# Shifted copies of the causal filter issued by GpSimd, and the filter's diagonal blocks built behind the first input tiles

## The chip, the core and the metric

The kernel runs on one core of one Trainium2 chip. The metric is the device time of one execution in microseconds (us). The engines of the core run their own instruction streams and meet at semaphores: TensorE (PE in the profile, its weight loads PEld), VectorE (DVE), ScalarE (ACT), GpSimd (POOL) and SyncE (SP), which here only issues DMAs.

## The reference, cut to what matters

Two transformer-like blocks of two layers each work on 256 tokens of width 1024, all in float32. The change touches the first layer alone, whose mixer is a gated causal depthwise filter over 31 taps:

```python
def conformer_conv(h, w_in, b_in, dw, dw_b, ln_g, ln_b, w_out, b_out):
    d = h.shape[-1]
    a, g = jnp.split(h @ w_in + b_in, 2, axis=-1)
    u = a * jax.nn.sigmoid(g)
    u = lax.conv_general_dilated(
        u, dw[:, None, :].astype(u.dtype), window_strides=(1,),
        padding=((CONV_WIDTH - 1, 0),),
        dimension_numbers=('NWC', 'WIO', 'NWC'),
        feature_group_count=d) + dw_b
    u = jax.nn.silu(layer_norm(u, ln_g, ln_b))
    return u @ w_out + b_out
```

What follows it (an MLP, attention, a second MLP, and the two mixers of the second block) is one long sequence of matrix products with weights that are read once from memory.

## The kernel before, in words

Features lie on the 128 partitions, in 8 tiles of 128, and the 256 tokens along the free axis. All weights are cut into 138 *units* of 128 x 2048 floats (8 contraction tiles by 256 output columns), and the modulation matrices into 72 chunks of the same 1 MB. `STREAM` is the fixed order of these 210 pieces, and SP loads them one after the other into `raw`, a ring of four slots (L459 to L462). Before piece n is loaded SP waits on `unit_consumed` until piece n - 4 has been used.

A weight unit is used in three steps. ACT rounds it to `w_hi` (L510), DVE subtracts to get `w_lo` and releases the slot (L843), and PE multiplies three times per tile (L1385 to L1387), high by high, and the two mixed terms. `w_hi` and `w_lo` are double buffers, so ACT can round unit w only when unit w - 2 is done on PE. A modulation chunk is used by DVE alone, in two dot products over 1024 elements (L875 in this layer).

Around the filter PE's order is written out by hand. The first eight units are four pairs: `conv_a` j and `conv_g` j make the channels of tiles 2j and 2j + 1, so unit 1 completes pair 0, unit 3 pair 1, unit 5 pair 2 and unit 7 pair 3. PE runs units 0 to 3, then the filter's part 0 (`conv(0)`), units 4 and 5, `conv(1)` and its sums, units 6 and 7, `conv(2)`, sums, `conv(3)`, sums. A pair is drained by ACT (the gate's tanh) and DVE (L990, L994), which write `U`, two units after PE has made it or, for unit 7, at the boundary. Drained pair j is what the shifted copies of part j read.

`conv(j)` (L1364 to L1377) is 64 small products over 32 output channels for each of two tiles. It needs two things. One is `DG[j]`, 64 diagonal blocks of 32 columns, which POOL builds in one tensor_tensor of 128 x 2048 (L813) and announces on `diag_ready`; blocks 0 and 3 lie in `C`, block 1 in `V`, block 2 in `HT`. The other is `U4`, four copies of each of four channel groups, shifted by 0 to 3 tokens: 16 DMAs from `V` to `FH` (parts 0 and 2) or `FL` (parts 1 and 3), 71 KB each, announced on `u_shifted` when all 16 have landed. `conv_summed` counts finished parts. After part 3 the layer norm needs the sums over all channels, so the work that follows the filter starts when `conv(3)` is done, and unit 8 (`conv_out`) behind that.

SP issues these copies inside its stream loop (L463 to L472): after piece `SHIFT_AT[j]` it waits until pair j is drained (for j of 2 and 3 also until part j - 2 is summed) and issues the 16 DMAs before it goes on to the next piece. POOL has little to do in this layer: it negates 16 numbers (L806), builds blocks 0 and 1 as soon as the parameters are there, block 2 when the first normalized input tiles are complete (`acts_lo` at 8, since `HT` is in use until then), and block 3 when part 0 is summed.

Of the kernel before, what the change touches and what calls it, by code (L numbers as in the profile page):

```python
# [34 lines left out]
RING = 4  # L35
SPLITS = 2
PAIRS = 3
HEADS = 16
# [3 lines left out]
SHIFTS = 4  # L42
STEPS = 8
CHANS = P // SHIFTS
REACH = T + SHIFTS * (STEPS - 1)
# [9 lines left out]
ALU = mybir.AluOpType  # L55
# [69 lines left out]
WHERE = []  # L125
# [6 lines left out]
    STREAM.append(("w", s))  # L132
NS = len(STREAM)
LAST_CHUNK = {c[1]: n for n, c in enumerate(STREAM) if c[0] == "mod"}
SHIFT_AT = [WHERE[s] + RING for s in (3, 5, 7, 8)]
BLOCK_2 = VEC[2, 0, 0]
COND_2_AT = STREAM.index(("mod", BLOCK_2, 0))
COND_2_UNIT = STREAM[COND_2_AT + 1][1]
# [16 lines left out]
DRAINED = []  # L155
# [19 lines left out]
SET = [KT * i for i in range(12)]  # L175
# [45 lines left out]
def head_of(k, off):  # L221

    return 4 * (2 * (k // 4) + off) + k % 4


def build(nc, stream, cols_in, cond_in, const_in, x_in, ctx_in, ws_in, bs_in, out):
    with ExitStack() as ctx:
        def sb(name, shape, dt=F32):
            return ctx.enter_context(nc.sbuf_tensor(name, shape, dt))

        def sem(name):
            return ctx.enter_context(nc.semaphore(name))
# [24 lines left out]
        neg_sink = sb("neg_sink", [P, HEADS])  # L257
# [37 lines left out]
        def cl(name, i=0, n=1):  # L295
            return col[:, COLS[name] + i:COLS[name] + i + n]


        U = V[:, 0:KT * (T + PAD)].rearrange("p (k t) -> p k t", k=KT)
# [37 lines left out]
        U4 = [m[:, 0:2 * SHIFTS * REACH].bitcast(F32).rearrange("p (i g x) -> p i g x", i=2, g=SHIFTS)  # L337
              for m in (FH, FL)]
# [6 lines left out]
        params_loaded = sem("params_loaded")  # L345
# [24 lines left out]
        acts_lo = sem("acts_lo")  # L370
        x_updated = sem("x_updated")
        drained = {"act": sem("drained_act"), "dve": sem("drained_dve"), "x": x_updated}
# [3 lines left out]
        u_shifted = [sem(f"u_shifted{b}") for b in range(2)]  # L376
        conv_summed = sem("conv_summed")
# [43 lines left out]
        sink_negated = sem("sink_negated")  # L421
# [32 lines left out]
        @block.sync  # L454
        def _(sp):
            sp.dma_start(cond[:, 0, :], cond_in[:, 0, :]).then_inc(cond_loaded, 16)
            sp.dma_start(col[:, :], cols_in).then_inc(params_loaded, 16)
            sp.dma_start(con[:, :], const_in[:, 0:RESIDENT]).then_inc(params_loaded, 16)
            for n in range(NS):  # L459
                if n >= RING:  # L460
                    sp.wait_ge(unit_consumed, n - RING + 1)
                sp.dma_start(raw[:, n % RING, :], stream[n]).then_inc(slot_loaded[n % RING], 16)  # L462
                if n in SHIFT_AT:  # L463
                    j = SHIFT_AT.index(n)
                    sp.wait_ge(drained["dve"], DRAINED[2 * j + 1][1])
                    if j >= 2:
                        sp.wait_ge(conv_summed, j - 1)
                    for a in range(SHIFTS):
                        for g in range(SHIFTS):
                            sp.dma_start(U4[j % 2][CHANS * a:CHANS * (a + 1), :, g, :],  # L470
                                         U[CHANS * g:CHANS * (g + 1), 2 * j:2 * j + 2, a:a + REACH])\
                                .then_inc(u_shifted[j % 2], 16)  # L472
                if n == 1:
                    sp.dma_start(X[:, :, :], x_in).then_inc(x_loaded, 16)
                if n == COND_2_AT:
                    sp.wait_ge(mod_step, MOD_DONE[BLOCK_2 - 1])
                    sp.dma_start(cond[:, :, :], cond_in[:, 1:3, :]).then_inc(cond_loaded, 16)
                if n == WHERE[MLP1 + RING]:
                    sp.wait_ge(acts_lo, SET[5])
                    sp.dma_start(C[:, :, :], ctx_in).then_inc(ctx_loaded, 16)  # L480
                if n == WHERE[CONV_OUT]:
                    sp.dma_start(WS[:, :, :], ws_in).then_inc(params_loaded, 16)
                    sp.dma_start(BS[:, :, :], bs_in).then_inc(params_loaded, 16)
                    for dst, name in ((alibi, "alibi"), (by_head, "by_head"), (spread, "spread")):
                        rows_, width = dst.shape
                        sp.dma_start(dst, const_in[0:rows_, CONST[name]:CONST[name] + width])\
                            .then_inc(params_loaded, 16)
                if n == WHERE[MIX_B + 4]:
                    sp.wait_ge(g_lo, 8)
                    sp.dma_start(SM[:, :, :].rearrange("p a b -> p (a b)"),  # L490
                                 const_in[:, CONST["window"]:CONST["cos"]]).then_inc(tables_loaded, 16)
                    sp.dma_start(WS[:, 0:4, :].rearrange("p a b -> p (a b)"),
                                 const_in[:, CONST["cos"]:NCONST]).then_inc(tables_loaded, 16)
            for k in range(0, KT, 2):
                sp.wait_ge(h_final, k + 2)
                sp.dma_start(out[:, k:k + 2, :], H[:, k:k + 2, :]).then_inc(out_stored, 16)
            sp.wait_ge(out_stored, 16 * (KT // 2))
# [3 lines left out]
        def _(act):  # L501
# [17 lines left out]
            def rstd(n):  # L519

                _, var, rs, _ = stat_rows(n)
                nc.scalar.preload_act_table(ACT.Sqrt)
                act.wait_ge(var_prep, 2 * (n + 1))
                A(rs, var, ACT.Sqrt).then_inc(rstd_ready, 1)
# [269 lines left out]
        @block.gpsimd  # L794
        def _(pool):
            scale = nc.gpsimd.tensor_scalar

            def set_sink(p):

                for off in range(2):  # L800
                    h = head_of(p // 2, off)
                    scale(S2[off][:, p % 3, 512:513], cl("sink", h), -1.0, None, ALU.mult)\
                        .then_inc(sink_set, 1)

            pool.wait_ge(params_loaded, 32)
            scale(neg_sink[:, :], cl("sink", 0, HEADS), -1.0, None, ALU.mult).then_inc(sink_negated, 1)  # L806
            for j in range(4):
                if j == 2:
                    pool.wait_ge(acts_lo, SET[1])
                if j == 3:  # L810
                    pool.wait_ge(conv_summed, 1)
                taps = cl("conv_dw", DIAGS * j, DIAGS)
                nc.gpsimd.tensor_tensor(DG[j], block_mask.unsqueeze(1).broadcast_to([P, DIAGS, CHANS]),  # L813
                                        taps.unsqueeze(2).broadcast_to([P, DIAGS, CHANS]), ALU.mult)\
                    .then_inc(diag_ready, 1)
            for p in range(KT):
                pool.wait_ge(alibi_inverse, p + 1)
                for t, (a, c) in enumerate(((0, P), (P, 3 * P))):
                    m = S1[1][:, p % 3, a:c]
                    scale(m, m, sm[:, p % 3, 10 + t:11 + t], None, ALU.mult).then_inc(alibi_scaled_pool, 1)  # L820
            pool.wait_ge(acts_lo, SET[10])
            pool.wait_ge(mod_step, MOD_DONE[-1])
            for p in range(3):
                set_sink(p)
            for p in range(HEADS):
                pool.wait_ge(pair_inverse, p + 1)
                m = S2[1][:, p % 3, 0:512]
                scale(m, m, sm[:, p % 3, 5:6], None, ALU.mult).then_inc(scaled_pool, 1)
                if p + 3 < HEADS:
                    set_sink(p + 3)  # L830
# [3 lines left out]
        def _(dve):  # L834
# [96 lines left out]
            def centre(n, src):  # L931

                m = LN_INDEX[n]
                mu, _, _, bank = stat_rows(n)
                dve.wait_ge(stat_done, MEAN_DONE[n])
                ts(mu, bank[:, T:2 * T], 1.0 / D, None, ALU.mult).then_inc(mean_ready, 1)
                dve.wait_ge(mean_ready, m + 1)
                for k in range(KT):
                    tt(src[:, k, :], src[:, k, :], mu, ALU.subtract).then_inc(centred, 1)
# [846 lines left out]
```

## Time and profile before

| | us |
|---|---|
| device time, median of 3 runs | 1316.63 |
| lowest and highest of them | 1315.44, 1320.04 |
| the profiled execution, device time | 1318.21 |
| the profiled execution, span of the trace | 1316.4 |

Times in rows are from the start of the span of the profiled execution. In a timeline row the first number is the start, the second the time from the start of the first to the end of the last of a group, then engine, line, operation, `out<-in` by names, and the count; brackets hold the idle time before it and who ended it. `SPq` is SP's queue of DMA issues: its duration is that of issuing, not of the transfer. Names in rows are those of the memory, so the copies are `FH<-V` and `FL<-V`, and the weight unit is `w_hi<-raw`. In windows the columns are the stretch, its length, busy time of each engine with the number of instructions, the clock that TensorE was granted as a share of its full speed, the busy share of the 16 DMA engines and the rate.

### The profile page before, as it was taken

Reading aid. Unit: us, or ns where it says so; the run is one execution under the profiler, and the core shown is the slowest. Engines: PE = TensorE matmul, PEld = TensorE weight load, DVE = VectorE, ACT = ScalarE, POOL = GpSimd, SP = SyncE. Lnnn points to the kernel's source line nnn. Section 1 sums busy time; section 2 is a strip of 40 time slices with the busy share of each in tenths; the row PEclk is TensorE's granted clock in tenths of the full one; section 3 lists DMA queues with packets and bytes.
Section 4 is the critical chain, followed back from the end, with each engine's and each line's share of the span. In section 5 each row is a group of like instructions: output and inputs, shape, how many; then the busy total and the mean of one; then the engine's idle time right before and its main releaser. Section 6 shows DMA issues by size and latency. Waiting matters only on the chain.

```text
span 1316.4 us, 20373 instructions
## 1 busy us (share of the span) xinstructions
PE 1190.1 (90%) x8654; PEld 1082.0 (82%) x8654; DVE 892.2 (68%) x1318; ACT 545.4 (41%) x713; POOL 65.2 (5%) x73
## 2 busy tenths in 40 slices
PE   1777779999989988879999999999999999899896
PEld 1765579999979877779999999988888888788676
DVE  8773487777777664777886865675866763785645
ACT  2412455554445355463545532322212221554762
POOL 2110000000000012000000000000000000000540
PEclk8788899999999989899999999999999999999899
DMA  9679175777776650466665444333343333141000
GB/s 355 237 255 319 41 256 211 270 269 273 267 278 266 216 190 13 165 244 236 251 244 210 175 180 145 125 132 124 146 164 134 133 128 120 66 158 65 1 1 33
DMA packets 37787, 233.62 MB, mean 177 GB/s; under 512 B 4656, under 2 KB 9008, under 8 KB 10432
## 3 DMA queue, kind: packets, MB, share of 16 engines
q1 hardware_dynamic: 37696, 232.32, 48.4%
q8 instruction: 68, 1.11, 0.3%
q14 instruction: 23, 0.19, 0.0%
HBM read 226.60 MB, written 1.05 MB: 173 GB/s over the span
## 4 chain that ended last, share of the span: by engine, by line
PE 73%; DVE 12%; ACT 6%; issue 3%; SPq 2%; DMA 2%; POOL 0%; ACTq 0%; DVEq 0%
PE prod L1385 22%; PE prod L1386 21%; PE prod L1387 21%; ACT w_hi L510 3%; DVE w_lo L843 3%; SPq L470 2%; PE misc L1342 2%; DVE raw L875 2%; DMA raw<-stream 2%; PE misc L1489 1%; PE prod L1574 1%; DVE rows L947 1%; PE prod L1373 1%; DVE rows L869 1%; PE misc L1586 1%
## 5 line engine op out<-in xcount | busy, mean ns | idle before, releaser
L843 DVE TENSOR_TENSOR w_lo<-raw,w_hi 128x2048 fp32r<-128x2048 f32 x138 | 318.5, 2308 | 298.9 <-ACT w_hi L510 298.8
L510 ACT ACTIVATE w_hi<-raw 128x2048 fp32r<-128x2048 f32 x138 | 264.2, 1914 | 532.5 <-PE prod L1387 499.9
L1385 PE MATMUL prod<-XH,w_hi 128*128 128x256 f32 (+1 forms) x1360 | 427.5, 314 | 58.7 <-DVE XL L962 39.6
L1386 PE MATMUL prod<-XL,w_hi 128*128 128x256 f32 (+1 forms) x1360 | 421.8, 310 | 0.0
L1387 PE MATMUL prod<-XH,w_lo 128*128 128x256 f32 (+1 forms) x1360 | 421.1, 310 | 0.0
L1385 PEld LDWEIGHTS prod<-XH,w_hi 128*128 128x128 f32 x1360 | 267.5, 197 | 75.5 <-issue 52.0
L1386 PEld LDWEIGHTS prod<-XL,w_hi 128*128 128x128 f32 x1360 | 268.1, 197 | 11.3 <-issue 0.7
L1387 PEld LDWEIGHTS prod<-XH,w_lo 128*128 128x128 f32 x1360 | 267.6, 197 | 10.8
L1385 PE MATMUL prod<-FH,w_hi 128*128 128x256 f32 (+1 forms) x640 | 195.4, 305 | 1.2 <-DVE w_lo L843 1.2
L1387 PE MATMUL prod<-FH,w_lo 128*128 128x256 f32 (+1 forms) x640 | 194.7, 304 | 0.0
L1386 PE MATMUL prod<-FL,w_hi 128*128 128x256 f32 (+1 forms) x640 | 194.7, 304 | 0.0
L1385 PEld LDWEIGHTS prod<-FH,w_hi 128*128 128x128 f32 x640 | 122.3, 191 | 6.6 <-DVE w_lo L843 1.6
L1386 PEld LDWEIGHTS prod<-FL,w_hi 128*128 128x128 f32 x640 | 122.3, 191 | 5.0
L1387 PEld LDWEIGHTS prod<-FH,w_lo 128*128 128x128 f32 x640 | 122.3, 191 | 4.9
L875 DVE CUSTOM_DVE_ANT_0 raw<-raw,cond 128x1024 f32<-128x1024 f32 x96 | 119.6, 1290 | 3.5 <-DMA raw<-stream 3.4
L1385 PE MATMUL prod<-w_hi,XH 128*128 128x256 f32 x352 | 100.9, 287 | 0.4 <-DVE XL L975 0.4
L1386 PE MATMUL prod<-w_lo,XH 128*128 128x256 f32 x352 | 99.6, 283 | 0.0
L1387 PE MATMUL prod<-w_hi,XL 128*128 128x256 f32 x352 | 99.6, 283 | 0.0
L1385 PEld LDWEIGHTS prod<-w_hi,XH 128*128 128x128 f32 x352 | 67.5, 192 | 2.5 <-issue 1.9
L1386 PEld LDWEIGHTS prod<-w_lo,XH 128*128 128x128 f32 x352 | 67.5, 192 | 0.5 <-issue 0.5
L1387 PEld LDWEIGHTS prod<-w_hi,XL 128*128 128x128 f32 x352 | 67.5, 192 | 0.0
L872 DVE CUSTOM_DVE_ANT_0 raw<-raw,cond 128x1024 f32<-128x1024 f32 x48 | 58.8, 1225 | 1.7
(224 smaller groups left out, 1181.1 us busy)
## 6 DMA issues: line engine op xcount, KB each, us to landing
raw<-stream SPq DMA_DIRECT2D x210, 1024.0 KB, 4.8
FH<-V SPq DMA_DIRECT2D x32, 71.0 KB, 3.6
FL<-V SPq DMA_DIRECT2D x32, 71.0 KB, 2.9
X<-x_features SPq DMA_DIRECT2D x1, 1024.0 KB, 11.2
C<-ctx_features SPq DMA_DIRECT2D x1, 1024.0 KB, 7.1
cond<-cond_rows SPq DMA_DIRECT2D x1, 1024.0 KB, 5.4
out_features<-HT SPq DMA_DIRECT2D x4, 256.0 KB, 2.1
cond<-cond_rows SPq DMA_DIRECT2D x1, 512.0 KB, 3.7
```

Source lines behind the costliest of these rows:

```text
L470: sp.dma_start(U4[j % 2][CHANS * a:CHANS * (a + 1), :, g, :], U[CHANS * g:CHANS * (g + 1), 2 * j:2 * j + 2, a:a + REACH])\
L510: A(w_hi[:, w % SPLITS, :, :].rearrange("p k c -> p (k c)"), raw[:, n % RING, :], ACT.Copy).then_inc(weight_hi, 1)
L843: tt(w_lo[:, w % SPLITS, :, :].rearrange("p k c -> p (k c)"), raw[:, n % RING, :], w_hi[:, w % SPLITS, :, :].rearrange("p k c -> p (k c)") ...
L869: vec.tensor_tensor_reduce(scrap, w, cond[:, 0, :], 1.0, 0.0, ALU.mult, ALU.add, got[:, 0, k:k + 1]).then_inc(dot_done, 1)
L872: ins = vec.tensor_tensor_reduce(w, w, cond[:, 1, :], 1.0, 0.0, ALU.mult, ALU.add, got[:, 1, k:k + 1])
L875: ins = vec.tensor_tensor_reduce(w, w, cond[:, 0, :], 1.0, 0.0, ALU.mult, ALU.add, got[:, 0, k:k + 1])
L947: vec.reciprocal(var, var).then_inc(var_prep, 1)
L1342: ins = mm(misc[:, bank, c:c + T], ones, src[:, k, :], start=(k == 0), stop=(k == KT - 1), skip_group_check=True)
L1373: ins = mm(conv_bank(j)[CHANS * g:CHANS * (g + 1), i, :], DG[j][:, SHIFTS * (STEPS * i + q) + g, :], U4[j % 2][:, i, g, SHIFTS * q:SHIFTS ...
L1385: mm(out, lhs_hi, rhs_hi, start=start, stop=False)
L1386: mm(out, lhs_hi, rhs_lo, start=False, stop=False)
L1387: return mm(out, lhs_lo, rhs_hi, start=False, stop=stop)
```

## The change

SP no longer issues the shifted copies, and its stream loop holds only loads. POOL issues them with the same access patterns, waits and semaphores, in the order of j. POOL's building of blocks 0, 1 and 2 now waits for the first input tiles (`acts_lo` at 8), and all three are built there in a row; block 3 is built between the copies of pair 1 and those of pair 2, after the wait for part 0.

```diff
-SHIFT_AT = [WHERE[s] + RING for s in (3, 5, 7, 8)]
...
                 sp.dma_start(raw[:, n % RING, :], stream[n]).then_inc(slot_loaded[n % RING], 16)
-                if n in SHIFT_AT:
-                    j = SHIFT_AT.index(n)
-                    sp.wait_ge(drained["dve"], DRAINED[2 * j + 1][1])
-                    if j >= 2:
-                        sp.wait_ge(conv_summed, j - 1)
-                    for a in range(SHIFTS):
-                        for g in range(SHIFTS):
-                            sp.dma_start(U4[j % 2][CHANS * a:CHANS * (a + 1), :, g, :],
-                                         U[CHANS * g:CHANS * (g + 1), 2 * j:2 * j + 2, a:a + REACH])\
-                                .then_inc(u_shifted[j % 2], 16)
...
-            pool.wait_ge(params_loaded, 32)
-            scale(neg_sink[:, :], cl("sink", 0, HEADS), -1.0, None, ALU.mult).then_inc(sink_negated, 1)
-            for j in range(4):
-                if j == 2:
-                    pool.wait_ge(acts_lo, SET[1])
-                if j == 3:
-                    pool.wait_ge(conv_summed, 1)
+            def build_blocks(j):
+
                 taps = cl("conv_dw", DIAGS * j, DIAGS)
                 nc.gpsimd.tensor_tensor(DG[j], block_mask.unsqueeze(1).broadcast_to([P, DIAGS, CHANS]),
                                         taps.unsqueeze(2).broadcast_to([P, DIAGS, CHANS]), ALU.mult)\
                     .then_inc(diag_ready, 1)
+
+            def shift_copies(j):
+
+                pool.wait_ge(drained["dve"], DRAINED[2 * j + 1][1])
+                if j >= 2:
+                    pool.wait_ge(conv_summed, j - 1)
+                for a in range(SHIFTS):
+                    for g in range(SHIFTS):
+                        nc.gpsimd.dma_start(U4[j % 2][CHANS * a:CHANS * (a + 1), :, g, :],
+                                            U[CHANS * g:CHANS * (g + 1), 2 * j:2 * j + 2, a:a + REACH])\
+                            .then_inc(u_shifted[j % 2], 16)
+
+            pool.wait_ge(params_loaded, 32)
+            scale(neg_sink[:, :], cl("sink", 0, HEADS), -1.0, None, ALU.mult).then_inc(sink_negated, 1)
+            pool.wait_ge(acts_lo, SET[1])
+            for j in range(3):
+                build_blocks(j)
+            for j in range(4):
+                shift_copies(j)
+                if j == 1:
+                    pool.wait_ge(conv_summed, 1)
+                    build_blocks(3)
```

## Rows read from the trace of the kernel before

**Rows 1.** The page, part 4: the chain that ended last, by line.

```profile
PE prod L1385 22%; PE prod L1386 21%; PE prod L1387 21%; ACT w_hi L510 3%; DVE w_lo L843 3%; SPq L470 2%; PE misc L1342 2%; DVE raw L875 2%; DMA raw<-stream 2%; PE misc L1489 1%; PE prod L1574 1%; DVE rows L947 1%; PE prod L1373 1%; DVE rows L869 1%; PE misc L1586 1%
```

**Rows 2.** Windows: last parts of the filter, and the rest of the kernel.

```profile
125.00:145.00 20.00, 19.45 (x267) 11.27 (x268) 0.00 (x0) 1.68 (x4) 0.00 (x0) 0.85 0.51 145
...
195.00:1290.00 1095.00, 1046.38 (x7399) 959.43 (x7400) 749.99 (x1104) 472.32 (x597) 48.08 (x64) 0.97 0.46 169
```

**Rows 3.** Timeline of SP's issues: four series of copies, and a load between two.

```profile
64.10 10.31 SPq L470 DMA_DIRECT2D FH<-V x16
...
85.12 10.91 SPq L470 DMA_DIRECT2D FL<-V x16
...
110.69 11.23 SPq L470 DMA_DIRECT2D FH<-V x16
121.96 0.58 SPq L462 DMA_DIRECT2D raw<-stream x1
122.65 10.94 SPq L470 DMA_DIRECT2D FL<-V x16
```

**Rows 4.** Line L470 alone: issue time of one copy, min/median/max in ns.

```profile
L470 SPq DMA_DIRECT2D FH<-V x32: 585/597/1164, 64.1 to 121.3; - x32
L470 SPq DMA_DIRECT2D FL<-V x32: 592/597/1343, 85.1 to 133.0; - x32
```

**Rows 5.** Timeline of PE: where parts and units of the filter's stage begin.

```profile
76.04 1.51 PE L1373 MATMUL misc<-FH,C 128*32 128x256 f32 x12 [5.83 <-DMA FH<-V]
...
84.93 0.39 PE L1385 MATMUL prod<-XH,w_hi 128*128 128x256 f32 x1
...
97.61 1.72 PE L1373 MATMUL misc<-FL,V 128*32 128x256 f32 x28 [0.90 <-DMA FL<-V]
...
105.43 0.47 PE L1385 MATMUL prod<-XH,w_hi 128*128 128x256 f32 x1
...
117.01 0.28 PE L1387 MATMUL prod<-XH,w_lo 128*128 128x256 f32 x1
125.55 0.65 PE L1373 MATMUL prod<-FH,HT 128*32 128x256 f32 x4 [8.27 <-DMA FH<-V]
```

**Rows 6.** The chain in order of time: parts 2 and 3 of the filter.

```profile
125.55 9.79 PE prod L1373 x128
...
136.41 7.04 PE misc L1373 x128
```

**Rows 7.** Timeline of ACT: rounding of unit 0 and of unit 7.

```profile
33.86 1.91 ACT L510 ACTIVATE w_hi<-raw 128x2048 fp32r<-128x2048 f32 x1 [4.90 <-DMA raw<-stream]
...
105.18 1.91 ACT L510 ACTIVATE w_hi<-raw 128x2048 fp32r<-128x2048 f32 x1 [12.22 <-DMA raw<-stream]
```

**Rows 8.** Timeline of POOL: blocks 1, 2 and 3.

```profile
11.07 3.69 POOL L813 TENSOR_TENSOR V<-con,col 128x2048 f32<-128x2048 f32 x1
45.05 3.73 POOL L813 TENSOR_TENSOR HT<-con,col 128x2048 f32<-128x2048 f32 x1 [30.29 <-DVE XL L962]
85.11 4.70 POOL L813 TENSOR_TENSOR C<-con,col 128x2048 f32<-128x2048 f32 x1 [36.34 <-PE misc L1373]
```

**Rows 9.** Timeline of DVE: first dot product, units 1 and 2, unit 3, drain of pair 3.

```profile
11.15 4.69 DVE L875 CUSTOM_DVE_ANT_0 raw<-raw,cond 128x1024 f32<-128x1024 f32 x1
...
46.28 6.84 DVE L843 TENSOR_TENSOR w_lo<-raw,w_hi 128x2048 fp32r<-128x2048 f32 x2 [1.32 <-ACT w_hi L510]
...
60.53 2.29 DVE L843 TENSOR_TENSOR w_lo<-raw,w_hi 128x2048 fp32r<-128x2048 f32 x1 [5.12 <-ACT w_hi L510]
...
118.66 0.88 DVE L994 SCALAR_TENSOR_TENSOR V<-prod,col,EV 128x256 f32<-128x256 f32 x2
```

**Rows 10.** Line L843 alone: duration of one subtraction, min/median/max in ns.

```profile
L843 DVE TENSOR_TENSOR w_lo<-raw,w_hi x138: 2278/2292/4640, 35.8 to 1289.3; 128x2048 fp32r<-128x2048 f32 x138
```

**Rows 11.** Windows of 5 us at the start: first and last of six.

```profile
5.00:10.00 5.00, 0.00 (x0) 0.00 (x0) 4.37 (x3) 0.86 (x4) 3.73 (x2) 1.00 0.99 373
...
30.00:35.00 5.00, 0.00 (x0) 0.00 (x0) 5.00 (x9) 1.14 (x1) 0.00 (x0) 0.50 0.98 354
```

## The prediction

> **What bounds the kernel now.** I read the page's chain first. Products of weight units on PE hold about two thirds of it, and SP's issuing of the shifted copies 2%, some 26 us [rows 1]. From 195 us to the end PE is busy for 1046 of 1095 us [rows 2], so that stretch takes over whatever start it is given: what the filter's stage wins or loses should reach the end nearly one to one. The question is when `conv(3)` ends, 136.41 + 7.04 = 143.4 us [rows 6].
>
> The second view is SP's timeline, for how long a series of 16 copies occupies its queue (10.3 to 11.2 us), and the third is PE's, for what PE waited on in that stage. The reader is to see two things. First, SP's blocked loads do cost something elsewhere: ACT waited 12.2 us for unit 7's weights [rows 7]. But PE was not starved of weights. It waited 5.8 us before part 0, 0.9 before part 1 and 8.3 before part 2, each time for copies [rows 5]. Second, the stage is a serial path that runs through a series of copies twice, whoever issues them: pair 0 drained, copies 0, part 0, units 4 and 5, part 1, units 6 and 7, pair 3 drained, copies 3, part 3. Copies 1 lie beside units 4 and 5.
>
> **The change part by part.**
>
> *Removed from SP.* The loads behind a series go out up to 11 us earlier. On the path above that is worth little, since PE never waited for a weight there. What it wins directly is this: copies 2 no longer start at 110.7, held up by unit 7's late weights, and copies 3 no longer wait for SP. Pair 3 is drained at 118.66 + 0.88 = 119.5 [rows 9], but SP begins copies 3 at 122.65, behind copies 2 and a load [rows 3]. That is 3.1 us.
>
> *Added to POOL: 64 DMA issues.* Let c be the pitch of one issue there. On SP it is 10.31 / 16 = 0.64 us, of which 0.60 is the instruction [rows 3, 4]. No row shows a DMA issued by POOL. Nearest rows below: the 0.58 of a load on SP [rows 3], and half of the copy's 0.64, 0.33, as the far end, since nothing in the trace excludes a cheaper issue. Above: the slowest copy on SP, 1.34 [rows 4]. For work that both engines do, POOL is slower: its block of 128x2048 takes 3.73 us where DVE's subtraction of that shape takes 2.29, a factor of 1.6 [rows 8, 10]. 1.6 x 0.64 = 1.04; I take c = 1.0 and keep 0.33 and 1.34 for the range.
>
> For this price only a page speaks: the Trainium skill, "DMA: Bandwidth & Descriptors", section Latency and other measured facts, gives about 1 us to the first byte for a DMA whose descriptors GpSimd's software makes and about 0.6 us for SP's hardware path; taken as pitches, an estimate from that page, the sum would come out like the one below. It speaks against this move.
>
> *The start.* POOL's blocks 0 and 1 leave the first 15 us. There DVE's first dot product took 4.69 us and ended when block 1 did (14.8) plus its own 1.1 [rows 8, 9]: two-input work of the two engines excludes each other. DVE may begin up to about 7 us earlier (two blocks of 3.7), but the DMA engines are 0.99 busy in the first and 0.98 in the last of six windows from 5 to 35 us [rows 11], and hardly less between, and unit 0 waits for its weights until 33.86 [rows 7]. So most of this is hidden by DMA. The gain is a fuller queue: 0 to 2.5 us, I take 1.3.
>
> *Blocks 0 to 2 in a row at 45 us.* Two more blocks, 7.4 us, fall where DVE makes `w_lo` of units 1 and 2. One block there already stretched the two from 4.6 to 6.84 [rows 9, 10]. DVE is idle for 5.1 us before unit 3 [rows 9], which covers that much; 7.4 - 5.1 = 2.3 us stays on unit 3 and the drain of pair 0. Ends: 0, if POOL yields, and 7.4, if the idle time does not fit. The other queue that feels it is SP's: two slots come free 4 to 7 us late, and one chunk of slack covers that. Block 3 stays behind part 0 and meets DVE as before (4.70, [rows 8]); queued behind it now are copies 2, which need pair 2 anyway.
>
> *The sum*, in the times of the profiled execution, with c = 1.0. Pair 0 drained: 64.1 + 2.3 - 1.3 = 65.1. Copies 0: 16 issues and 2.5 to land (before: 1.6 to 3.6 from the last issue's end to PE's start, [rows 3, 5]): 83.6. Part 0 behind PE's wait takes 84.93 - 76.04 = 8.9: 92.5. Units 4 and 5 (84.93 to 97.61, less 0.9 of waiting): 11.8, so 104.3. Copies 1 are issued by 65.1 + 32 = 97.1 and landed by 99.6: hidden. Part 1 and its sums, 7.8: 112.1. Units 6 and 7, 105.43 to 117.29, 11.9: 124.0. Pair 2 is drained 110.69 - 105.18 = 5.5 after ACT may round unit 7, that is at 109.8; copies 2 last to 125.8, land at 128.3, and part 2 (9.8) with sums (0.9) ends at 139. Pair 3 is drained 119.5 - 117.3 = 2.2 after unit 7: 126.2. POOL is free by then (125.8), copies 3 last to 142.2, land at 144.7. PE has waited 5.7 us, so part 3 costs what part 0 did, 8.9, not 7.0: 153.6. That is 10.2 us later than 143.4.
>
> The slope is 32 us for each us of c, as two series lie on the path. Put on the profiled execution the sum gives 1318.2 + 10 = 1328 (span 1316.4 + 10); that execution is 1.6 above the median, and on the median of 1316.6 it gives 1327.
>
> The wait of PE before parts 0, 2 and 3 also lowers its clock. In the stretch with part 2 and part 3 the granted clock was 0.85 of full speed [rows 2], and a part after a long wait took 8.9 and 9.8 us against 7.0 [rows 5, 6]; that is in the sum.
>
> **The rivals.**
>
> *POOL issues at SP's price* (c near 0.64, the point from which no loss remains about 0.68). Same path: copies 0 land at 77.8, unit 7 ends at 118, pair 3 is drained at 120.3, copies 3 go out at once and land at 133.0, part 3 ends at 142: 1.4 us sooner, 1315. For it: SP's issue is the same request. Against: the factor of 1.6 above. Range within 4 us of before: c from 0.56 to 0.81.
>
> *POOL issues faster than SP*, the side on which the change gains. With c = 0.33 copies 0 land at 72.9, unit 7 ends at 113, part 3 at 131: 12 us sooner, 1305. It decides from c below 0.56. For it: POOL only hands a request on, and its smallest tasks are short. Against: no row shows any issue of this form under 0.585 us [rows 4].
>
> *Issuing on POOL is held up by DVE.* If what POOL does for a copy excludes DVE's two-input work as its blocks do, each copy may wait for a running subtraction or dot product, and c rises to about 1.5 in the stretch where DVE is busy (halfway between 0.64 and the subtraction's 2.29). Then POOL's queue itself is the path: copies 1 end at 113, copies 2 run from 117.8 to 141.8, copies 3 to 165.8, part 3 ends near 177: +34 us, 1350. For it: the lock is plain for the blocks [rows 8, 9]. Against: issuing a copy reads no tile through DVE's ports that the trace shows. The Trainium skill, "SBUF — State Buffer", section Who interferes with whom, says that DVE in its two-port modes starves such descriptor making, while a two-input operation takes only the read side; by that rule the short gate operation alone would hold POOL up, and this rival would fall.
>
> **How the numbers follow.** About 0.3%, 4 us, is what a measurement of this kernel can tell from no change. Forecast (c from 0.81 to 1.34, 1320 to 1343): 0.50. SP's price (1312.5 to 1320.5): 0.22. Faster issue: 0.13. Held up by DVE, or slower than 1.34: 0.15. So faster 0.13, same 0.22, slower 0.65. The range 1311 to 1348 leaves out the lower part of the faster rival and the upper half of the last one, together 2 in 10; the bound of c at 1.34 gives 1343 (copies 2 and 3 then back to back on POOL), and the bounds of the start and of the blocks add 1 and 5.
>
> **What would show it.** The pitch of POOL's 16 issues between first and last decides: near 1.0 right, 0.64 or below wrong. PE's waits for copies before parts 0 and 3 should grow to about 13 and 6 us, and `conv(3)` should end near 154. ACT's wait for unit 7's weights should be gone. The first dot product on DVE should take 1.2 us, and unit 0 still start near 33 us; if unit 0 starts before 30, the start was mis-sized. DVE should lose about 7 us to blocks between 45 and 63. If the stage's length does not reach the end, the claim of one to one is wrong.

## The result and the profile after

The changed kernel takes 1332.33 us (median; 1331.57 to 1333.32), beside 1316.04 for the kernel before in the same series: a ratio of 1.0119, 95% interval 1.0095 to 1.0143. It is slower by 16 us, where 10 were forecast. Its profiled execution took 1333.32 us with a span of 1331.5.

POOL's timeline is the view to begin with. Before, POOL had two lines from 42 us on, for blocks 2 and 3 [rows 8]; now these are its lines there, up to the second half of copies 2.

```profile
42.48 3.73 POOL L797 TENSOR_TENSOR C<-con,col 128x2048 f32<-128x2048 f32 x1 [36.13 <-DVE XL L968]
46.17 5.77 POOL L797 TENSOR_TENSOR V<-con,col 128x2048 f32<-128x2048 f32 x1
51.90 5.79 POOL L797 TENSOR_TENSOR HT<-con,col 128x2048 f32<-128x2048 f32 x1
63.68 6.54 POOL L808 DMA_DIRECT2D FH<-V  x12 [6.00 <-DVE V L1000]
81.27 2.13 POOL L808 DMA_DIRECT2D FH<-V  x4 [11.05 <-issue]
83.39 4.21 POOL L808 DMA_DIRECT2D FL<-V  x8
90.24 2.12 POOL L808 DMA_DIRECT2D FL<-V  x4 [2.63 <-issue]
100.93 2.11 POOL L808 DMA_DIRECT2D FL<-V  x4 [8.57 <-issue]
103.06 3.75 POOL L797 TENSOR_TENSOR C<-con,col 128x2048 f32<-128x2048 f32 x1
117.49 6.39 POOL L808 DMA_DIRECT2D FH<-V  x12 [10.69 <-DVE V L1000]
134.53 2.11 POOL L808 DMA_DIRECT2D FH<-V  x4 [10.65 <-issue]
...
```

The reader is to see two things. The issue itself is cheap: 6.54 / 12 = 0.545 us, less than SP's 0.64. And it stops. Copies 0 go out as 12; then POOL stands for 11.05 us without a semaphore that explains it (`issue`); then 4 go out. Copies 2 do the same with 10.65 us. Between them 12 go out at a stretch again (4 + 8), then 4, then 4. The series of 16 lasts 19.7 us instead of 10.3.

The `FH<-V` issues of line L808 by themselves, duration of one as min/median/max in ns, answer to [rows 4]; below them is the time from an issue to its landing, in us, for all 64 copies:

```profile
L808 POOL DMA_DIRECT2D FH<-V x32: 533/536/737, 63.7 to 136.1; - x32
...
DMA to landing us min/median/max: 1.9/6.5/11.1
```

The chain in order of time shows what the two stops do. It answers to [rows 6].

```profile
82.86 7.02 DMA FH<-V
90.02 8.63 PE misc L1379 x128
...
136.11 6.29 DMA FH<-V
142.53 9.67 PE prod L1379 x128
...
153.26 7.04 PE misc L1379 x128
```

Part 0 starts at 90.0 instead of 76.0 and part 2 at 142.5 instead of 125.6, each after its last copy, which took 7.0 and 6.3 us from the start of its issue to its landing. Part 3 follows part 2 and its sums without a wait and ends at 160.3, 16.9 us later than before. Almost all of that is still there at the end: 15.1 us between the two profiled executions.

SP's queue now holds loads alone; this line takes the place of the first series and the loads around it in [rows 3]. Its 105.78 us are the stretch from the first of these loads to the last, with SP's waits for free slots in it:

```profile
3.54 105.78 SPq L461 DMA_DIRECT2D raw<-stream  x23
```

Four loads now go out between 65.7 and 72.5 us, while before SP issued none from 64.1 to 74.4. The loads that are no longer held back keep the DMA engines full in just the stretch in which copies 0 and 1 have to land (windows, columns as in [rows 2]; the share of 1.02 is the last but one number; it was 0.81 before):

```profile
65.00:95.00 30.00, 9.48 (x102) 7.15 (x104) 15.94 (x25) 2.64 (x3) 13.68 (x26) 0.66 1.02 309
```

At the start, ACT's rounding of unit 0 and of unit 7, and DVE's first dot product and its work beside the three blocks, answer to [rows 7, 9]:

```profile
31.29 1.91 ACT L499 ACTIVATE w_hi<-raw 128x2048 fp32r<-128x2048 f32 x1 [4.98 <-DMA raw<-stream]
...
110.45 1.92 ACT L499 ACTIVATE w_hi<-raw 128x2048 fp32r<-128x2048 f32 x1 [3.84 <-PE prod L1393]
```

```profile
9.04 1.23 DVE L881 CUSTOM_DVE_ANT_0 raw<-raw,cond 128x1024 f32<-128x1024 f32 x1 [1.35 <-DMA raw<-stream]
...
43.72 10.37 DVE L849 TENSOR_TENSOR w_lo<-raw,w_hi 128x2048 fp32r<-128x2048 f32 x2 [1.32 <-ACT w_hi L499]
```

### The profile page after: what moved, and what is told of

It is laid out like the page before. It is cut to its first block, busy times and chain, and to the rows that moved or that the text cites. A ratio compares the mean times of both kernels' runs of the same rounds, so it can differ in the third digit from the quotient of the medians.

```text
span 1331.5 us, 20373 instructions
## 1 busy us (share of the span) xinstructions
PE 1187.3 (89%) x8654; PEld 1079.2 (81%) x8654; DVE 888.7 (67%) x1318; ACT 545.6 (41%) x713; POOL 101.9 (8%) x137
## 3 DMA queue, kind: packets, MB, share of 16 engines
q0 software_dynamic: 2048, 4.66, 1.5%
## 4 chain that ended last, share of the span: by engine, by line
PE 72%; DVE 12%; ACT 6%; issue 5%; DMA 3%; POOL 1%; SPq 0%; ACTq 0%; DVEq 0%
PE prod L1391 21%; PE prod L1392 21%; PE prod L1393 21%; DVE w_lo L849 3%; ACT w_hi L499 3%; PE misc L1348 2%; DVE raw L881 2%; DMA raw<-stream 2%; POOL FH L808 1%; PE misc L1379 1%; PE misc L1495 1%; DMA FH<-V 1%; PE prod L1580 1%; DVE rows L953 1%; PE prod L1379 1%
## 5 line engine op out<-in xcount | busy, mean ns | idle before, releaser
L849 DVE TENSOR_TENSOR w_lo<-raw,w_hi 128x2048 fp32r<-128x2048 f32 x138 | 322.0, 2334 | 314.2 <-ACT w_hi L499 314.1
L881 DVE CUSTOM_DVE_ANT_0 raw<-raw,cond 128x1024 f32<-128x1024 f32 x96 | 116.3, 1253 | 4.1 <-DMA raw<-stream 3.9
L878 DVE CUSTOM_DVE_ANT_0 raw<-raw,cond 128x1024 f32<-128x1024 f32 x48 | 58.8, 1225 | 1.7
```

Of the source, the lines that this page charges most:

```text
L849: tt(w_lo[:, w % SPLITS, :, :].rearrange("p k c -> p (k c)"), raw[:, n % RING, :], w_hi[:, w % SPLITS, :, :].rearrange("p k c -> p (k c)") ...
L878: ins = vec.tensor_tensor_reduce(w, w, cond[:, 1, :], 1.0, 0.0, ALU.mult, ALU.add, got[:, 1, k:k + 1])
L881: ins = vec.tensor_tensor_reduce(w, w, cond[:, 0, :], 1.0, 0.0, ALU.mult, ALU.add, got[:, 0, k:k + 1])
```

## The experiments

Two suspects came out of the trace. RING: POOL can issue only 12 copies, and the 13th waits until those have landed. SHARE: copies land slowly because loads that SP no longer holds back use the same DMA engines. A third, LOCK, is the rival of the prediction in which DVE's work holds POOL up.

The landings in the trace of the changed kernel (16 semaphore increments for each copy, taken in the order of issue) say more of the stop than the timeline. The first three of copies 0 had landed by 69.42, before POOL stopped at 70.22, so no more than nine were under way then: it is not a count of copies under way. POOL goes on at 81.27, 0.45 us after the twelfth copy landed, which took the 11.1 us shown above.

RING has an arithmetic from the page: the Trainium skill, "DMA: Bandwidth & Descriptors", sections Terms and The descriptor swizzle, has descriptors of 16 bytes, software-made ones in rings in SBUF, and one completion descriptor per engine and side besides those for data. The kernel's scratch of 1024 bytes would then be 64 places for an engine, a copy of 32 x 2 rows over 16 engines takes 4 + 1 of them, and 64 / 5 gives 12 copies; an estimate from that page, which the 12 of the trace agrees with, and 128 / 5 gives 25 for twice the scratch.

**ring_doubled.** The scratch is doubled; to make room, `bst` moves into `SM`, which is free when `bst` is used.

```diff
-        bst = sb("bst", [P, 4, 8, 6])
+        bst = SM[:, 0, 0:192].rearrange("p (t j n) -> p t j n", t=4, j=8)
...
-... dynamic_dma_scratch_size=1024)
+... dynamic_dma_scratch_size=2048)
```

> The changed kernel with twice the scratch from which GpSimd's DMAs are issued (2048 instead of 1024 bytes of a partition; the small statistics tile bst moves into SM to make room). Theory RING: the pause of 11.0 us after 12 of 16 copies is a full ring; with 2048 the first series of 16 goes out in one run of about 8.5 us (16 x 0.53). Theory SHARE: what is landing in that pause is slow because the loads, no longer held back by SP, use the same DMA engines; then copies 0 are issued without a pause but still land only near 82 to 85 us, where they landed at 89.9. Theory LOCK (DVE's work holds POOL up): the pause stays. Times: RING alone, with copies landing 2.5 us after the issue, part 0 starts near 75 and the kernel takes about 1308; RING and SHARE together, part 0 near 83, 1318 to 1324; LOCK: 1332 as the changed kernel.

Measured: 1327.0 us beside 1318.64 for the kernel before on that chip, ratio 1.0062 (1.0045 to 1.0080). POOL's timeline, and the chain for copies 0:

```profile
63.97 8.63 POOL L808 DMA_DIRECT2D FH<-V  x16 [6.00 <-DVE V L1000]
82.21 8.46 POOL L808 DMA_DIRECT2D FL<-V  x16 [9.61 <-DVE V L1000]
```

```profile
63.97 8.10 POOL FH L808 x15
72.06 14.35 DMA FH<-V
```

The pause is gone from copies 0 and 1, so RING holds and LOCK falls: DVE's work in that stretch is the same. About half of the loss goes with it, less than expected (1318 to 1324 us with RING and SHARE together). SHARE is the suspect for the rest: the last copy is issued at 72.1 and lands 14.35 us later, and part 0 starts at 86.5, later than the 83 expected.

**loads_held.** The small ring, and SP waits where it used to issue:

```diff
+SHIFT_AT = [WHERE[s] + RING for s in (3, 5, 7, 8)]
...
+                if n in SHIFT_AT:
+                    j = SHIFT_AT.index(n)
+                    sp.wait_ge(u_shifted[j % 2], 16 * SHIFTS * SHIFTS * (j // 2 + 1))
```

> The changed kernel, but SP holds its loads back at the same four places as the kernel before did, until the 16 copies of that part have landed; POOL still issues them, with the small ring. Theory SHARE: without new loads the first 12 copies land within about 3 us of their issue, so the pause after them shrinks from 11.0 to about 3 us and copies 0 land near 78 us instead of 89.9. If the pause had nothing to do with the loads it stays at 11. The total is not clear beforehand, as the loads then come late: 1320 to 1332 by SHARE, 1335 or more otherwise.

Measured: 1330.12 us, ratio 1.0092 (1.0073 to 1.0110). POOL's timeline:

```profile
63.93 6.54 POOL L812 DMA_DIRECT2D FH<-V  x12 [6.00 <-DVE V L1004]
72.86 2.12 POOL L812 DMA_DIRECT2D FH<-V  x4 [2.39 <-issue]
88.65 6.32 POOL L812 DMA_DIRECT2D FL<-V  x12 [13.67 <-DVE V L1004]
```

and the chain:

```profile
72.86 1.59 POOL FH L812 x3
74.45 1.93 DMA FH<-V
```

SHARE holds as well. With no new loads beside them copies 0 land 1.93 us after the start of the last issue, and the ring's pause shrinks from 11.05 to 2.39, because the pause lasts until the first 12 copies have landed: the twelfth landed at 72.41, and POOL goes on at 72.86, again 0.45 us later. But little of it is won: the loads that SP now holds back bring the weights late. Pair 1 is drained at 88.4 instead of 80.0, copies 2 begin at 115.44 and stop again for 7.31 us, beside loads issued before the hold, and part 2 starts at 132.8, still 7 us later than before.

**blocks_alone.** The kernel before, with only the other half of the change: POOL waits for the first input tiles and builds blocks 0 to 2 in a row; SP keeps the copies.

```diff
+            pool.wait_ge(acts_lo, SET[1])
             for j in range(4):
-                if j == 2:
-                    pool.wait_ge(acts_lo, SET[1])
                 if j == 3:
```

> The kernel before, with only the building of blocks 0 and 1 moved behind the first input tiles; SP issues the copies as before. From the changed kernel's trace: unit 0 is rounded 2.6 us earlier (31.3 instead of 33.9) and the blocks cost about 1.9 us of that again before pair 0 is drained. Theory: part 0 starts 0.7 us earlier than before and the time is 1315 to 1316. Rival: the blocks at 45 us also delay loads and with them later units; then 1317 to 1320.

Measured: 1317.58 us beside 1318.64, ratio 0.9994 (0.9982 to 1.0006). No change that can be measured. SP begins copies 0 0.43 us earlier than in [rows 3]:

```profile
63.67 10.35 SPq L470 DMA_DIRECT2D FH<-V  x16
```

The filter's stage ends at 143.05 instead of 143.45. Moving the blocks gains about what it costs.

**issue_alone.** The changed kernel with the blocks built where they were before, so that only the issuing is moved.

```diff
-            pool.wait_ge(acts_lo, SET[1])
             for j in range(3):
+                if j == 2:
+                    pool.wait_ge(acts_lo, SET[1])
                 build_blocks(j)
```

> The changed kernel, with blocks 0 and 1 built at the start as before; POOL issues the copies. Theory: the loss lies in the issuing alone, so this takes as long as the changed kernel or 1 us longer, 1332 to 1334. Rival (the row of three blocks is a good part of the loss): 1325 or less.

Measured: 1335.08 us, ratio 1.0129 (1.0114 to 1.0144). The interval overlaps that of the whole change, so the whole loss lies in the issuing. The pause is there again:

```profile
64.20 6.53 POOL L808 DMA_DIRECT2D FH<-V  x12 [15.61 <-DVE V L1001]
80.26 2.12 POOL L808 DMA_DIRECT2D FH<-V  x4 [9.53 <-issue]
```

**ring_and_hold.** Both cures together: the scratch of ring_doubled and SP's wait of loads_held. If RING and SHARE are all there is, nothing of the loss should be left.

> The changed kernel with the doubled scratch and with SP's loads held back until the copies of a part have landed: both suspected causes taken away at once. Theory (RING and SHARE are all of the loss): copies 0 are issued in 8.6 us from 64 without a pause and land 2 us later, near 74.5, which is 1 to 1.5 us before the kernel before; copies 3 no longer wait behind copies 2 on SP; part 3 ends 3 to 5 us before the kernel before, and the time is 2 to 5 us below it. Rival (something else of POOL's path costs time too): still above the kernel before by 3 us or more.

Measured: 1319.28 us beside 1318.39, ratio 1.0007 (0.9996 to 1.0017). No loss is left, but the gain that I expected isn't there either. Copies 0 went out without a pause, and PE started part 0 2 us earlier than in [rows 5]:

```profile
74.08 4.50 PE L1383 MATMUL misc<-FH,C 128*32 128x256 f32 x40 [4.36 <-DMA FH<-V]
```

The chain of copies 2 takes it away again, and POOL's timeline of copies 3 shows the doubled ring's own end:

```profile
110.22 7.63 POOL FH L812 x15
118.15 7.76 DMA FH<-V
126.05 8.99 PE prod L1383 x128
```

```profile
118.68 4.87 POOL L812 DMA_DIRECT2D FL<-V  x9
126.40 3.69 POOL L812 DMA_DIRECT2D FL<-V  x7 [2.85 <-issue]
```

Loads that were held back for copies 0 and 1 are under way when copies 2 go out (DMA share 0.96 from 95 to 125 us), so these take 7.76 us to land, and part 2 starts at 126.05 where it was 125.55. In the kernel before they took 4.09 us to land, at a share of 0.95. Held loads come back later. Copies 2 and 3 go out in one run of 16 + 9 = 25 before POOL stops: twice the scratch gives the 25 of the estimate. In copies 0 and 1, where the first 16 had landed before the others went out, POOL did not stop.

In ratios: 1.0119 for the change, 1.0062 with the large ring, 1.0092 with held loads, 1.0007 with both. Alone they win 0.57 and 0.27 per cent, together 1.12. In the traces the filter's stage ends 8.3 and 7.0 us earlier than with the change alone, and 17.2 earlier with both. That the two together win more than their sum, as it would be if each left the other as the next wait, lies within the intervals and is not shown.

**half_by_sp.** Does a shorter series help if no one engine has to issue all of it? SP issues 8 copies of each series, POOL the other 8 (a semaphore of its own for each), with the blocks as in blocks_alone. Eight fit the small ring.

```diff
+BY_SP, BY_POOL = range(0, 16, 2), range(1, 16, 2)
...
-                    for a in range(SHIFTS):
-                        for g in range(SHIFTS):
...
+                    for i in BY_SP:
+                        a, g = divmod(i, SHIFTS)
```

> The changed kernel, but SP issues every second copy at the places of the kernel before (8 of 16) and POOL the others, each counted on a semaphore of its own; small ring, since 8 copies fit it. Theory PATH (two series lie on the path to part 3, so a shorter series pays twice): a series takes 5.2 us instead of 10.3; if its copies land at once, part 0 starts near 71 and the time is 7 to 10 us below the kernel before. With SHARE, POOL's half lands beside the loads that SP starts 5 us earlier, part 0 starts at 73 to 76, and the gain is 2 to 6 us. Rival (loads out of SP's way are what matters): no more than 1 us below.

**split_all.** The same, with ACT's queue in POOL's place: ACT issues its 8 just ahead of the roundings of units 4, 6 and 8 and of the one after. POOL issues none.

```diff
+                if s in (4, 6, 8, 9):
+                    shift_copies((4, 6, 8, 9).index(s))
```

> The kernel before with blocks 0 and 1 behind the first input tiles, and with every second copy of each part issued by ACT instead of SP (8 each); POOL issues none. ACT's issues stand before its rounding of units 4, 6, 8 and 9. Theory PATH: a series takes about 5.2 us, part 0 starts near 71, and two series on the path give 7 to 10 us less than the kernel before. With SHARE, the half on ACT's own queue lands beside loads for parts 1 and 2 and some of it is lost: 3 to 7 us less. Rival (ACT's issues delay its rounding and the tanh of the gate on the path): slower than the kernel before.

Measured: half_by_sp 1315.44 us, ratio 0.9979 (0.9970 to 0.9989); split_all 1313.93, ratio 0.9979 (0.9964 to 0.9994). Both are a little faster than the kernel before, by 0.2% in the ratio. The stage ends at 139.5 and 138.1 instead of 143.45. The executions of split_all lie between 1310.8 and 1319.6 us, and the profiled one, 1311.74, is among the shortest. PE in split_all, SP's queue for copies 2 (ACT's share goes out from 106.27 to 111.68), and the chain behind them:

```profile
74.07 4.29 PE L1389 MATMUL misc<-FH,C 128*32 128x256 f32 x49 [4.52 <-DMA FH<-V]
```

```profile
106.26 5.11 SPq L472 DMA_DIRECT2D FH<-V  x8
```

```profile
111.06 10.06 DMA FH<-V
121.26 8.71 PE prod L1389 x128
```

Issuing a series takes 5.4 us now, half of before. For copies 2 that hardly counts: the last one needs 10.06 us to land. In half_by_sp it is 12.14.

**split_ends.** As split_all, but ACT helps only with copies 0 and 3, the two series that the prediction had on the path; SP issues all of copies 1 and 2.

> As split_all, but ACT takes its half of the copies of parts 0 and 3 alone, the two series that lie on the path; SP issues all of parts 1 and 2. Theory PATH: these two are the ones that count, so it gives at least what split_all gives, 7 to 12 us less than the kernel before, if copies 2 on SP do not become the path. If copies 2 on SP (10 us after pair 2 is drained) hold up part 2 instead, 4 to 6 us less.

Measured: 1317.51 us, ratio 0.9992 (0.9983 to 1.0002), against what I expected. Copies 2 begin at 109.0 and take 11.32 us to issue, and PE waits for them:

```profile
109.01 11.32 SPq L472 DMA_DIRECT2D FH<-V  x16
```

```profile
125.13 1.50 PE L1389 MATMUL prod<-FH,HT 128*32 128x256 f32 x11 [8.41 <-DMA FH<-V]
```

So the second series on the path is copies 2, not copies 3. The trace of the kernel before shows it already: there part 3 follows part 2 and its sums at once (125.55 + 9.79 + 1.06 = 136.41, [rows 6]).

**split_all_held and half_by_sp_held.** SP waits, after its own 8 copies, until all 16 have landed, and only then goes on with loads. If SHARE costs split_all the 10 us of landing, this should give them back; the rival is that the weights come late by as much.

```diff
+                    sp.wait_ge(u_shifted[j % 2], 16 * SHIFTS * SHIFTS * (j // 2 + 1))
```

> split_all (SP and ACT issue 8 copies each), and SP holds its loads back until all 16 copies of the part have landed, not only until its own 8 are issued. In split_all the copies of part 0 landed 4.5 us after their last issue and those of part 2 9.6 us after it, with loads running beside them. Theory SHARE: with the loads held they land in 2 to 3 us, part 0 starts near 72 instead of 74.1, part 2 no longer waits, and the time is 3 to 6 us below split_all, 8 to 10 below the kernel before. Rival (the loads held 2 to 4 us longer make units 5 and 7 late instead): as split_all or slower.

> half_by_sp (SP and POOL issue 8 copies each, small ring), and SP holds its loads back until all 16 copies of the part have landed. Theory SHARE: POOL's copies then land in 2 to 3 us instead of 7 after their last issue, part 0 starts near 72 instead of 75.8, and the time is 3 to 6 us below half_by_sp. Rival (the held loads make units 5 and 7 late): as half_by_sp or slower.

Measured: 1318.54 us, ratio 0.9999 (0.9990 to 1.0007), and 1319.02, ratio 1.0001 (0.9992 to 1.0010). The rival was right. The small gain of both is gone. In split_all_held part 0 starts 0.2 us earlier than in split_all. Copies 2 begin 4.6 us later, since the loads behind copies 0 and 1 now wait for their landing and ACT rounds unit 7 at 105.3 instead of 100.8, and they still need 9.59 us to land (SP's queue and the chain):

```profile
110.86 5.49 SPq L472 DMA_DIRECT2D FH<-V  x8
```

```profile
115.86 9.59 DMA FH<-V
```

**split_late_tables.** So don't hold loads back, but take some out of the stretch that no one needs there. Ahead of unit 8 SP also loads five tables (`WS`, `BS`, two into `SM`, `GX`; 1.3 MB) that only later layers use. Here they are loaded a few units into the first MLP; the rest is split_all.

```diff
-                if n == WHERE[CONV_OUT]:
+                if n == WHERE[MLP0 + 4]:
```

> split_all, and the five tables of 1.3 MB that SP loads between piece 24 and piece 25 for much later stages (WS, BS, SM twice, GX) are loaded four units into the first MLP instead. Theory SHARE: from 95 to 125 us the DMA engines are the common resource (busy share 0.95 in the kernel before), so 1.3 MB less, about 4 us of transfer at the 318 GB/s of that stretch, lets copies 2 land earlier: PE's wait of 3.4 us before part 2 shrinks to 0 to 2 and the time is 1 to 4 us below split_all. Rival (the copies' landing there does not hang on other traffic): as split_all, 1314.

Measured: 1310.78 us beside 1318.15, ratio 0.9945 (0.9927 to 0.9962): faster than the kernel before and than the changed one. The chain, then PE's start of part 2 and the windows from 95 to 125 us, each of split_all first and then of split_late_tables (the last two numbers of a window are DMA share and GB/s):

```profile
111.23 6.46 DMA FH<-V
117.82 7.11 PE prod L1389 x128
...
128.20 7.11 PE misc L1389 x128
```

```profile
121.26 5.05 PE L1389 MATMUL prod<-FH,HT 128*32 128x256 f32 x60 [3.36 <-DMA FH<-V]
```

```profile
117.82 2.54 PE L1389 MATMUL prod<-FH,HT 128*32 128x256 f32 x41 [0.33 <-DMA FH<-V]
```

```profile
95.00:125.00 30.00, 25.11 (x268) 20.15 (x272) 9.86 (x15) 6.23 (x8) 0.00 (x0) 0.89 1.02 334
```

```profile
95.00:125.00 30.00, 28.55 (x357) 23.16 (x358) 9.65 (x13) 6.24 (x8) 0.00 (x0) 0.94 0.86 286
```

Copies 2 are issued at the same time as in split_all (106.1), and land 3.6 us sooner after their last issue. PE waits 0.33 us for them instead of 3.36, and its part 2 takes 7.1 us instead of 8.7: the wait is gone and with it the lower clock behind it (granted 0.94 in this stretch instead of 0.89). The stage ends at 135.3. What is late next is copies 3: ACT issues the last of them until 126.6, it lands at 128.1, and PE stands from 126.0 to 128.2 before part 3.

How much the tables give beside split_all is less sure. The interval of split_late_tables ends at 0.9962, where that of split_all begins at 0.9964. Of the 2.8 us by which the stage ends earlier, the two profiled executions have 0.4 left at their ends (spans of 1309.6 and 1310.0): ACT rounds unit 10 2.8 us earlier, but then waits 3.56 us for the weights of unit 11 instead of 1.47, and rounds unit 16 only 0.3 us earlier.

## Why the prediction came out as it did

*The size and the place.* Slower by 16 us where 10 were forecast, and in outline the forecast's mechanism, series of copies that take longer and that PE waits for, is the one that the trace shows. That the size came near is luck, as the next three paragraphs show: the price of an issue, the landing and the second series on the path were all wrong. The claim of one to one held nearly: 16.85 us at the end of the stage, 16.84 at the first unit behind it (175.72 instead of 158.88), 15.1 at the end.

*The step that failed is c.* The prediction took it as a steady 1.0 us for one issue, by the factor of 1.6 between POOL's and DVE's work on a tile. One issue takes 0.53 to 0.545. By that pitch alone the rival "faster issue" would have held, and by the prediction's slope the kernel would have gained some 4 us (10.2 - 32 x 0.455, an estimate). It lost, first because the ring stops POOL for 11 us in copies 0 and in copies 2: 19.7 / 16 = 1.23 us for each copy on the average, which happens to lie between the bounds of 0.33 and 1.34. The sum came near for a reason that it did not contain. ring_doubled shows this: with the pause gone in copies 0 the pitch is 8.63 / 16 = 0.54, and the ratio falls from 1.0119 to 1.0062. What is left of the loss there is the landing: ring_and_hold, with both gone, has 1.0007. The Trainium skill's times to the first byte, taken as pitches in the prediction, pointed to a loss too; as a pitch its 1 us for software's DMAs misses, since that issue is the cheaper one here, 0.53 against SP's 0.60.

*The second term that failed is the landing.* 2.5 us were taken from before's 1.6 to 3.6, counted from the last issue's end; counted so, 6.5 and 5.8 were measured. It stood in the step "Removed from SP", which costed the loads that go out earlier at "little". They have a price, and not on SP: before, a load could only follow the series in SP's queue; now it meets the copies on the DMA engines. loads_held (1.93 us) and ring_doubled (14.35) show it.

*The path, its second series.* The prediction had copies 0 and copies 3 on it. After the change it was copies 0 and copies 2. Before, the chain ran through copies 0, 1 and 2, joined by loads in SP's queue; this load, issued behind copies 1, is the one that unit 7, pair 2 and with them copies 2 waited for:

```profile
96.70 8.46 DMA raw<-stream
```

Part 3 starts right behind part 2 and its sums, at 136.41 in [rows 6] and at 153.26 now. So the 3.1 us by which SP was late with copies 3 could win nothing by themselves.

Copies 0: forecast landed at 83.6, measured 89.9. That is -1.4 from the beginning of the series, +3.7 from its length, +4.0 from landing. Copies 2: forecast 128.3, measured 142.4: +7.7 from a later pair 2, +3.2 from the series, +3.3 from landing. Of the 7.7, 6.4 are the later part 0; the other 1.3 are mostly DVE's, which was busy with dot products until 113.66 when ACT had rounded unit 7 at 112.37. The prediction had PE wait 13 us before part 0 and 6 before part 3. It waited 20.5 before part 0, 12.6 before part 2, and not at all before part 3:

```profile
90.02 6.25 PE L1379 MATMUL misc<-FH,C 128*32 128x256 f32 x84 [20.52 <-DMA FH<-V]
```

```profile
142.53 1.94 PE L1379 MATMUL prod<-FH,HT 128*32 128x256 f32 x16 [12.57 <-DMA FH<-V]
```

With copies 2 that late, part 3 finds its own copies landed and PE busy just before, and takes 7.04 us instead of 8.9. So 14.1 us at copies 2 become 6.7 at the end of the stage (160.3 against 153.6): 5.7 of forecast waiting and 1.9 of a slow part 3 did not come, and a few tenths of gaps did.

*Smaller terms.* The start was mis-sized: unit 0 is rounded at 31.29 instead of 33.86, a gain of 2.57, a little over the upper bound of 2.5 and not the 1.3 taken. The blocks: pair 0 drained at 63.38 instead of 64.08, so they cost 2.57 - 0.70 = 1.87 us, taken 2.3; DVE's two subtractions beside them last 10.37 us together where two alone take 4.6. Together the two are 1.7 us better than forecast; POOL begins its issues 0.3 us after the drain, which leaves the -1.4 above. The first dot product takes 1.23 us (1.2 forecast). ACT's wait for unit 7's weights is gone, as forecast, and wins nothing: behind the late part 0 unit 7 is rounded at 110.45, where it was 105.18.

*The rival "held up by DVE" falls.* The 64 issues took 533 to 545 ns, but for one of 737 at most, while DVE's subtractions and dot products ran. The rule of the Trainium skill that the prediction named ("SBUF — State Buffer", Who interferes with whom), by which two-input work does not stop such issuing, agrees with the trace.

## What to carry to other kernels

A DMA series that is moved to a free engine's queue also frees the transfers that stood behind it; ask what these meet on the DMA engines, and cost a series to its landing, not to its last issue. When GpSimd issues it, the whole series has to fit the ring (here 12 copies in 1024 bytes of scratch), or the rest waits in the middle until the first copies have landed. Holding back other loads took away what the two divided versions had won (0.9999 and 1.0001 instead of 0.9979), but moving loads that nobody needs yet out of the stretch gave 0.55 per cent together with a series that two queues share.

## What the runs showed of the hardware

- GpSimd's issue of a copy of this form costs 0.53 to 0.545 us back to back, less than SP's 0.585 to 0.64 [rows 3, 4]. I had expected it to be dearer.
- With a scratch of 1024 bytes it stops after 12 copies, with 2048 after 25 (seen once, in ring_and_hold). It does not go on with the first landing: after the change it goes on 0.45 us after the twelfth copy's landing, 0.35 after the sixteenth's (89.89, POOL again at 90.24, with 8 later copies still under way) and 0.46 after the twenty-eighth's (100.47 and 100.93), and the second 32 copies repeat all three. This is the pattern 12, 4, 8, 4, 4. Why it waits for just these landings stays open, and a scratch above 2048 wasn't tried.
- A copy of 71 KB on GpSimd's queue, the last of copies 0, lands 1.93 us after its issue when SP issues no loads beside it (loads_held), and 14.35 when loads of 1 MB run beside it (ring_doubled). The Trainium skill, "DMA: Bandwidth & Descriptors", section Queues, rings and completion order, has each DMA engine take turns between its queues, one packet at a time; that a queue of small packets is slow beside one of large transfers fits it, but these runs don't show the turns themselves.
- Copies on SP and ACT are not free of it: in split_all the last one took 10.06 us to land, with the loads that SP had issued ahead still under way (DMA share 1.02).
